# Sample tokens' attention values: probabilities as weights in four column groups, cached values streamed, then a transpose

**Profile.** How to read it: one execution, slowest core, us unless ns; L and a number is a source line. 1 busy time by engine, 2 the same in 40 slices (tenths; PEclk the granted TensorE clock), 3 DMA queues, 4 the chain that set the end, 5 groups by cost and what they waited for, 6 DMA issues and landing times.

```text
span 2581.3 us, 37222 instructions
## 1 busy us (share of the span) xinstructions
PE 2426.8 (94%) x15244; PEld 1504.9 (58%) x15244; DVE 1393.5 (54%) x2515; ACT 1045.3 (40%) x1336; POOL 831.1 (32%) x509
## 2 busy tenths in 40 slices
PE   6996768999999897999999999999999999999999
PEld 3442446664694675777777777677754444444444
DVE  5234264536434599665858575210016767776774
ACT  5445522225314223445656565644422323332332
POOL 3323111112103212333232323233346565566500
PEclk9997766789869998999999999999999999999999
DMA  4422225421412202333655565663357878888863
GB/s 157 130 75 98 82 62 208 158 102 66 165 64 68 98 1 79 129 133 133 191 166 178 166 192 181 202 221 133 133 198 303 328 297 327 321 334 319 323 232 146
DMA packets 200555, 445.13 MB, mean 172 GB/s; under 512 B 18417, under 2 KB 83970, under 8 KB 192194
## 3 DMA queue, kind: packets, MB, share of 16 engines
q1 hardware_dynamic: 168562, 326.26, 36.7%
q0 software_dynamic: 31824, 116.48, 12.4%
HBM read 358.40 MB, written 84.02 MB: 171 GB/s over the span
## 4 chain that ended last, share of the span: by engine, by line
PE 62%; DMA 16%; DVE 11%; ACT 5%; issue 3%; SPq 1%; POOL 1%; DVEq 0%; ACTq 0%
PE banks L722 26%; PE banks L372 14%; DMA arena<-g_dram 9%; PE banks L762 9%; DMA arena<-u_t 6%; PE banks L696 2%; PE banks L570 2%; PE banks L663 2%; DVE arena L1691 2%; DVE arena L1709 1%; ACT arena L1239 1%; DVE arena L1695 1%; DVE arena L1698 1%; ACT arena L1228 1%; SPq L818 1%
## 5 line engine op out<-in xcount | busy, mean ns | idle before, releaser
L722 PE MATMUL banks<-arena 128*128 128x320 f16 x6144 | 842.0, 300 | 16.0 <-issue 13.7
L722 PEld LDWEIGHTS banks<-arena 128*128 128x128 f16 x6144 | 599.9, 98 | 248.3 <-issue 16.7
L762 PE MATMUL banks<-arena 128*128 128x512 f16 x3072 | 665.6, 380 | 7.5 <-DVE arena L1698 6.7
L762 PEld LDWEIGHTS banks<-arena 128*128 128x128 f16 x3072 | 300.4, 98 | 372.6 <-DVE arena L1698 9.1
L976 POOL TENSOR_TENSOR arena<-arena 128x1024 f16<-128x1024 f32 x128 | 287.6, 2248 | 671.0 <-ACT arena L1231 671.0
L372 PE MATMUL banks<-arena 128*128 128x512 f16 x1632 | 366.8, 388 | 18.6 <-POOL arena L872 11.8
L872 POOL TENSOR_TENSOR arena<-arena 128x2048 f16<-128x2048 f32 x40 | 163.2, 4085 | 424.1 <-ACT arena L1009 423.9
L372 PEld LDWEIGHTS banks<-arena 128*128 128x128 f16 x1632 | 162.1, 100 | 219.0 <-issue 23.5
L1691 DVE TENSOR_TENSOR arena<-arena 128x512 f32<-128x512 f32 x128 | 88.2, 689 | 344.5 <-DMA arena<-g_dram 344.5
L1247 ACT ACTIVATE arena<-arena 128x1024 f16<-128x1024 f32 x128 | 134.7, 1053 | 306.4 <-DMA arena<-v_t 221.8
L970 POOL DMA_INDIRECT arena<-v_t,arena x128 | 168.2, 1314 | 170.5 <-DVE arena L1709 142.0
(11 more groups left out here) (211 smaller groups left out, 2313.9 us busy)
## 6 DMA issues: line engine op xcount, KB each, us to landing
arena<-u_t SPq DMA_DIRECT2D x128, 512.0 KB, 4.0
arena<-v_t SPq DMA_DIRECT2D x128, 512.0 KB, 8.0
g_dram<-arena SPq DMA_DIRECT2D x128, 320.0 KB, 2.4
w_dram<-arena SPq DMA_DIRECT2D x16, 2048.0 KB, 10.0
arena<-w_dram SPq DMA_DIRECT2D x32, 1024.0 KB, 5.2
arena<-g_dram SPq DMA_DIRECT2D x128, 256.0 KB, 9.1
arena<-w_in SPq DMA_DIRECT2D x12, 1024.0 KB, 5.2
arena<-bias_p POOLq DMA_DIRECT2D x32, 256.0 KB, 3.2
```

The lines of the kernel that those rows point to most:

```text
L722: mm = pe.matmul(PS[:, 2 * (n % 2) + i, 0:320], u16[:, n % RING, a, kk, :], b[:, kk, 320 * i:320 * i + 320], start=(kk == 0 and x == 0), s ...
L762: mm = pe.matmul(PS[:, g, :], a16[:, m % YRING, a, t * P:(t + 1) * P], v16[:, m % YRING, b, half * 512:(half + 1) * 512], start=(m == 0 an ...
```

**Old kernel.**

| | before |
|---|---|
| time, median of 3 runs | 2584.77 us (2580.36 to 2588.53) |
| span of the profiled execution | 2581.3 us |
| TensorE busy | 2426.8 us (94%) |
| VectorE busy | 1393.5 us (54%) |
| ScalarE busy | 1045.3 us (40%) |
| GpSimd busy | 831.1 us (32%) |
| chain that ended last, shares | PE 62%, DMA 16%, DVE 11%, ACT 5%; L570 2%, L663 2% |
| 450 to 500 us (self attention) | PE busy 49.49, DVE 27.00, ACT 14.23 us; granted clock 0.80 |
| 690 to 756 us (cross attention) | PE busy 66.00, DVE 14.89, ACT 8.61 us; granted clock 0.59 |

**Reference program.**

```python
def chunk_band_attention_sample(q, k_new, v_new, k_cache, v_cache, rel_bias):   # 8 heads of 64
    ...
    k_all = jnp.concatenate([k_cache.astype(k_new.dtype), k_new], axis=1)       # 512 cached + 16 new frames
    v_all = jnp.concatenate([v_cache.astype(v_new.dtype), v_new], axis=1)
    ...
    p = jax.nn.softmax(scores, axis=-1).astype(v_all.dtype)
    o = jnp.einsum('bhqk,bkhd->bqhd', p, v_all)

def cross_attend(h, mem_k, mem_v, w_cq, g_cq, w_co):                            # 4 heads of 256, 256 memory tokens
    q = rmsnorm((h @ w_cq).reshape(b, t, X_HEADS, X_HEAD_DIM), g_cq)
    s = jnp.einsum('bqhd,bkhd->bhqk', q, mem_k.astype(q.dtype)).astype(jnp.float32) * (X_HEAD_DIM ** -0.5)
    p = jax.nn.softmax(s, axis=-1).astype(q.dtype)
    o = jnp.einsum('bhqk,bkhd->bqhd', p, mem_v.astype(q.dtype)).reshape(b, t, X_WIDTH)
    return o @ w_co
```

**Patch.** The transposed probabilities become the weights, 32 columns at a time in four column groups of TensorE (a pair of heads each in self attention, one head in cross attention), and the cached values are the moving side. The result has (head, token) on the partitions and is copied by ScalarE to a new buffer `ov`; one step later TensorE transposes it (once in self attention, twice in cross attention), and VectorE takes from it the blocks that belong together. The work on a sample unit's output is one step later, and the loads of the next cached values wait for the new product.

```diff
@@ -164,6 +164,7 @@
         PT_sb = at(TM + SM * NEWK, SM, 5, P)
         QB = at(BI, 4, DEC_B, 32)
         vn = at(TM + SM * (NEWK + 640), 2, 512)
+        ov = at(TM + SM * (NEWK + 640) + 1024, 2, 256)
         topif = AR[:, TM:TM + 128].bitcast(F16).rearrange("p (x h k) -> p x h k", x=2, h=PH)
         sg = at(TM + 128, 2, P)
         top_v = at(TM + 1280, NT, 2 * PH, TOPK)
@@ -324,6 +325,9 @@
 
         SMU = spread([("p", h, qt) for qt in range(PT_TILES) for h in range(AH)])
         XU = spread([("p", hp, qt) for qt in range(PT_TILES) for hp in range(2)])
+        def values_key(unit, name, m):
+            return (name + "v" if unit[0] == "s" else name, m)
+
         bias_use = {m: n for n, m in enumerate(m for m, unit in enumerate(SMU) if unit[0] == "p")}
 
         NORMS = {"mix": (0, NT, lambda t: X[:, t, :], hT),
@@ -562,16 +566,20 @@
                     drained(pe, "PT2", m)
                     pe.wait_ge(vc_s[a % 2], 16 * (a // 2 + 1))
                     pe.wait_ge(vn_s[a % 2], 16 * (a // 2 + 1))
-                    ps, done = open_group(pe, ("o", m))
-                    for h in range(AH):
-                        o = 64 * (h % 2)
-                        out = ps[o:o + 64, (h // 2) * DEC_T:(h // 2 + 1) * DEC_T]
-                        for k in range(4):
-                            pe.matmul(out, vc_ring[:, a % 2, k, h * 64:(h + 1) * 64],
-                                      PT_sb[:, m % SM, k, DEC_T * h:DEC_T * (h + 1)], start=(k == 0), stop=False)
-                        mm = pe.matmul(out, vn[0:DEC_T, a % 2, h * 64:(h + 1) * 64],
-                                       PT_sb[0:DEC_T, m % SM, 4, DEC_T * h:DEC_T * (h + 1)], start=False, stop=True)
+                    ps, done = open_group(pe, ("ov", m))
+                    for k in range(5):
+                        rows = P if k < 4 else DEC_T
+                        for p in range(4):
+                            c = slice(p * P, (p + 1) * P)
+                            rhs = vc_ring[:, a % 2, k, c] if k < 4 else vn[0:DEC_T, a % 2, c]
+                            mm = pe.matmul(ps[32 * p:32 * p + 32, 0:P], PT_sb[0:rows, m % SM, k, 32 * p:32 * p + 32],
+                                           rhs, start=(k == 0), stop=(k == 4), tile_position=(0, 32 * p))
                     mm.then_inc(done, 1)
+
+            def att_turn(m):
+                drained(pe, "ov", m)
+                ps, done = open_group(pe, ("o", m))
+                pe.transpose(ps[:, 0:P], ov[:, SMU[m][1] % 2, 0:P], ident).then_inc(done, 1)
 
             for m in range(len(SMU) + 3):
                 if m < len(SMU):
@@ -580,6 +588,8 @@
                     att_probs(m - 2)
                 if m >= 3:
                     att_values(m - 3)
+                if m >= 4 and SMU[m - 4][0] == "s":
+                    att_turn(m - 4)
             for t in range(NT):
                 drained(pe, "ogT", t)
                 for m, (kind, a, qt) in enumerate(SMU):
@@ -644,7 +654,7 @@
             def x_values(m):
                 kind, a, qt = XU[m]
                 drained(pe, "xPT", m)
-                ps, done = open_group(pe, ("xo", m))
+                ps, done = open_group(pe, ("xo" if kind == "p" else "xov", m))
                 if kind == "p":
                     if m == 0:
                         for u in range(8, 10):
@@ -658,11 +668,19 @@
                                                PT_sb[:, m % SM, 2 * i + k, :], start=(k == 0), stop=(k == 1))
                 else:
                     pe.wait_ge(mvc_s[a % 2], 16 * (a // 2 + 1))
-                    for j in range(2 * XH):
-                        for k in range(2):
-                            mm = pe.matmul(ps[:, j * DEC_T:(j + 1) * DEC_T], mvc_ring[:, a % 2, k, j * P:(j + 1) * P],
-                                           PT_sb[:, m % SM, k, 32 * (j // 2):32 * (j // 2) + DEC_T],
-                                           start=(k == 0), stop=(k == 1))
+                    for k in range(2):
+                        for h in range(XH):
+                            mm = pe.matmul(ps[32 * h:32 * h + 32, 0:NMEM], PT_sb[:, m % SM, k, 32 * h:32 * h + 32],
+                                           mvc_ring[:, a % 2, k, h * NMEM:(h + 1) * NMEM], start=(k == 0),
+                                           stop=(k == 1), tile_position=(0, 32 * h))
+                mm.then_inc(done, 1)
+
+            def x_turn(m):
+                drained(pe, "xov", m)
+                ps, done = open_group(pe, ("xo", m))
+                for half in range(2):
+                    mm = pe.transpose(ps[:, half * P:(half + 1) * P], ov[:, XU[m][1] % 2, half * P:(half + 1) * P],
+                                      ident)
                 mm.then_inc(done, 1)
 
             for m in range(len(XU) + 3):
@@ -672,6 +690,8 @@
                     x_probs(m - 2)
                 if m >= 3:
                     x_values(m - 3)
+                if m >= 4 and XU[m - 4][0] == "s":
+                    x_turn(m - 4)
             for t in range(NT):
                 for m, (kind, a, qt) in enumerate(XU):
                     if (qt == t and kind == "p") or (kind == "s" and t == NT - 1):
@@ -926,7 +946,7 @@
                         full(pool, "s", m)
                         load_keys(b + 2)
                 if m >= 3 and SMU[m - 3][0] == "s" and SMU[m - 3][1] + 2 < DEC_B:
-                    full(pool, "o", m - 3)
+                    full(pool, "ov", m - 3)
                     load_values(SMU[m - 3][1] + 2)
 
             full(pool, "s", len(SMU) - 1)
@@ -939,7 +959,7 @@
                 pool.dma_start(mvc_ring[:, b % 2, :, :], mv_c[b]).then_inc(mvc_s[b % 2], 16)
 
             for b in range(2):
-                full(pool, "o", SMU.index(("s", DEC_B - 2 + b, 0)))
+                full(pool, "ov", SMU.index(("s", DEC_B - 2 + b, 0)))
                 load_memkeys(b)
                 load_memvalues(b)
             for u in range(12, 15):
@@ -949,7 +969,7 @@
                     full(pool, "xs", m)
                     load_memkeys(XU[m][1] + 2)
                 if m >= 3 and XU[m - 3][0] == "s" and XU[m - 3][1] + 2 < DEC_B:
-                    full(pool, "xo", m - 3)
+                    full(pool, "xov", m - 3)
                     load_memvalues(XU[m - 3][1] + 2)
             full(pool, "xs", len(XU) - 1)
             split(15)
@@ -1154,16 +1174,24 @@
             def probs_out(m):
                 kind, a, qt = SMU[m]
                 if m >= SM:
-                    full(act, "o", m - SM)
+                    full(act, *values_key(SMU[m - SM], "o", m - SM))
                 copy_out(PT_sb[:, m % SM, 0:(qt + 1 if kind == "p" else 4), :], "PT", m)
                 if kind == "s":
                     copy_out(PT_sb[0:DEC_T, m % SM, 4, :], "PT2", m)
+
+            def values_out(units, name, m, width):
+                b = units[m][1]
+                if b >= 2:
+                    full(act, name, units.index(("s", b - 2, 0)))
+                copy_out(ov[:, b % 2, 0:width], name + "v", m)
 
             for m in range(len(SMU) + 2):
                 if m < len(SMU):
                     softmax_exp(m)
                 if m >= 2:
                     probs_out(m - 2)
+                if m >= 3 and SMU[m - 3][0] == "s":
+                    values_out(SMU, "o", m - 3, P)
                 if m >= len(SMU):
                     full(act, "s", len(SMU) - 1)
                     split_half(11, m - len(SMU))
@@ -1198,8 +1226,10 @@
                     x_exp(m)
                 if m >= 2:
                     if m >= SM + 2:
-                        full(act, "xo", m - 2 - SM)
+                        full(act, *values_key(XU[m - 2 - SM], "xo", m - 2 - SM))
                     copy_out(PT_sb[:, (m - 2) % SM, 0:(4 if XU[m - 2][0] == "p" else 2), :], "xPT", m - 2)
+                if m >= 3 and XU[m - 3][0] == "s":
+                    values_out(XU, "xo", m - 3, 2 * P)
             full(act, "xs", len(XU) - 1)
             for u in (15, 16):
                 for h in range(2):
@@ -1503,16 +1533,25 @@
                     o = 64 * (a % 2)
                     put_halves(mixT, slice(o, o + 64), a // 2, slice(qt * P, (qt + 1) * P), ps[o:o + 64, 0:P], free)
                 else:
-                    put_halves(mixT, slice(0, P), slice(0, 4), slice(SEQ + DEC_T * a, SEQ + DEC_T * (a + 1)),
-                               ps[:, 0:64].rearrange("p (c t) -> p c t", c=4), free)
+                    cols = slice(SEQ + DEC_T * a, SEQ + DEC_T * (a + 1))
+                    for par in range(2):
+                        rows = slice(64 * par, 64 * par + 64)
+                        src = ps[rows, 0:P].rearrange("p (c par t) -> p par c t", c=4, par=2)[:, par]
+                        if par == 0:
+                            link(dve, dve.tensor_copy(mixT[rows, 0, 0:4, cols], src), dve_step)
+                            dve.tensor_tensor(mixT[rows, 1, 0:4, cols], src, mixT[rows, 0, 0:4, cols], ALU.subtract)
+                        else:
```

(16 more changed lines are left out.)

**Estimate beforehand.** TensorE was taken to set the pace in both attention stages. Self attention's 44 us less 6 us, and cross attention's 24 us, gave 38 + 24 = 62 us saved: 2522 us, between 2502 and 2546 us.

**Effect.** The edit saved 4.1% of the run time.

The kernel after takes 2487.43 us (median of 4 runs, 2481.62 to 2488.88) and the kernel before 2586.65 us (4 runs, 2580.36 to 2590.8). The ratio is 0.9594, with a 95% interval of 0.9567 to 0.9622: faster by about 4%, where 2522 us was predicted and 2502 us was the lower end of the range.

What follows compares the result with a forecast made beforehand.

Steps and rivals of the forecast that it cites:

- In both attention stages TensorE sets the pace: Both attention stages: TensorE busy 49.49 of 50 us between 450 and 500 us, cached values' matmuls the chain's largest share.
- The old cost: Sample units' old value matmuls: 7.4 to 10.3 us a unit in self attention, about 44 us for all eight in cross attention.
- The new cost in self attention: Self attention's 20 new value matmuls over 128 columns: 2 to 2.8 us a unit, plus 0.2 to 0.3 us for the transpose.
- The 64 ns: Time of one of the scores' 16 entries, used to price self attention's new value matmuls.
- Cross attention's 1.02 us: Cross attention's new values: eight matmuls shaped like its scores, in four column groups, 1.02 us a unit.
- the transposes (0.37 us for two): Cross attention: two transposes take 0.37 us, making 1.4 us a unit with the values at full clock.
- The groups do not overlap: Both stages' new values: some 9 us a self-attention unit, 7 us a cross-attention unit; about 2605 us; chance of slower 0.03.
- Self attention saves about 5.5 us a unit, 44 us: Self attention: new values save about 5.5 us a unit, 44 us, before some is given back.
- cross attention saves 28 us on TensorE: Cross attention: new values save 28 us of TensorE time, before load limits.
- 6 us of self attention's gain given back: Self attention: 6 us of the saving returns, as VectorE's some 10 us per four units becomes nearly as long as TensorE.
- Loads allow a cross-attention unit every 5.5 to 6 us: Cross attention: two 1 MB loads per unit allow one unit every 5.5 to 6 us, so 24 us are counted.

**Why the prediction was right in direction and wrong in size.**

The main cause of the gain is the form in which the sample units' values were computed, with a weight load for every 16 moving columns, on the engine that set the pace of both stages. It cost TensorE in two ways, about equally. The matmuls themselves took long: in self attention the eight units' values took 67.4 us (7.4 to 10.3 us each) and take 13.5 us (1.36 to 2.45 us each); in cross attention they took 44 us (3.48 to 6.64 us each) and take 9 us (1.00 to 1.46 us each). And the form drew the granted clock down, for the values and for everything around them, which the prediction left out: the clock rose from 0.73 to 0.93 in self attention and from 0.63 to 0.93 in cross attention. Of the 90.0 us that the two stretches lost, 18 to 24 us in cross attention are the clock's by measurement, and about 28 us in self attention by an estimate. The time fell by 99.2 us, where 62 us were predicted. A ratio below is a kernel's time over that of the kernel before, and a stretch runs from the first to the last matmul of the sample units' values in self attention, and from their first scores to their last values in cross attention.

**"In both attention stages TensorE sets the pace", and the values are on the chain.** Right. TensorE was busy 138.6 of 140.2 us in self attention's stretch, and all 66.00 us between 690 and 756 us in cross attention, and the two stretches account for 90.0 of the 94.2 us between the profiled spans. With the change in self attention alone the kernel took 2528.88 us (ratio 0.9769), with all of it 2487.43 us (0.9594).

**The old cost, read as 7.4 to 10.3 us a unit in self attention and 44 us in all in cross attention.** Right. In cross attention the pace is not set by the streaming. At the full clock a cross-attention unit's 16 matmuls with 128 columns of weights, 32 entries of the trace since each float32 matmul runs as two, took 3.48 us, 109 ns an entry, and 3.57 us when they streamed 128 columns instead of 16; at the lower clock they took 6.64 us, 208 ns an entry. The Trainium skill, TensorE: Matmul & The Clock Gate, section on LDWEIGHTS, has a weight load at its number of columns over 1.2, an estimated 107 ns for 128; the 109 ns at the full clock agree. In self attention the number of weight columns does not give the cost: with 64 columns the entries took 71 ns over 128 rows and 105 ns over 16 rows, where by that section 64 columns would be an estimated 53 ns. The Trainium skill, TensorEngine Tiling (Array Packing), "When to Use Tiling", names the swap of stationary and streaming sides with column tiling for a narrow right side, and this case is an instance of it.

**The new cost in self attention, put at 2 to 2.8 us a unit.** Too high: it is 1.43 us at the full clock, 36 ns for each of 40 entries. The 64 ns came from score matmuls of 256 columns and was taken as a cost per entry; it was the time of the streaming, four groups at once, and with 128 columns it is about half. The forecast was too high by 0.6 to 1.4 us a unit, 5 to 11 us in all. Cross attention's 1.02 us was right (1.04), and so were the transposes (0.37 us for two).

**"The groups do not overlap", the way to a slower kernel.** The groups do overlap: 16 entries with 256 moving columns took 1.04 us in four groups and 3.46 us one after the other. And without them the kernel would not have been slower. With the product still turned round, but all 128 columns of weights at once and no groups, the kernel took 2548.06 us, ratio 0.9836: a unit's self-attention values then take 6.05 us in place of 1.43, cross attention's 3.46 in place of 1.04. The groups with their narrow weights are worth about 61 us of the time (50.8 us in the two stretches), and about 40 us of gain remain without them.

**"Self attention saves about 5.5 us a unit, 44 us" and "cross attention saves 28 us on TensorE".** These are the terms that failed. TensorE's busy time fell by 62.6 us (138.6 to 76.0 us in the stretch) and by 42.2 us (77.9 to 35.7 us). The larger part of the miss is a term put at nothing: only the values' own time was subtracted and every other matmul was left at its old length, though the stages stood at clocks of 0.80 and 0.59 in the windows read. The others gave about 11 us in self attention (62.6 - 53.9 + 2.6, the transposes being new) and about 10 us in cross attention. The rest of the miss is the new values, which were priced too high, about 7 us in self attention and 4 us in cross attention, where part of them was counted at half clock.

In cross attention a prompt unit's scores went from 3.60 to 1.73 us, and a sample unit's from 1.89 us, at the lower clock, to 1.02 us, with no change to them. That this is the clock, and that the clock follows the form of the values' matmuls, was shown by streaming 128 columns past the same weights in place of 16: eight times the columns and no matmul less. In the kernel before, the stretch fell by this from 80.3 to 56.1 us; behind the new self attention it fell from 74.6 to 56.4 us at a clock of 0.97 in place of 0.68, the kernel from a ratio of 0.9769 to 0.9685. The new form on top brings it to 45.2 us. So 18 to 24 us of cross attention's gain are the clock's and 11 us the cheaper matmuls'.

In self attention, over the same stretch of time, the sample scores fell from 13.5 to 9.2 us of busy time and the prompt values from 26.1 to 21.6 us, untouched by the change. The same widening of the old values there raised the clock from 0.73 to 0.93 and took 11.6 us off the stage's other matmuls (71.2 to 59.6 us), which is the 11 us that the change gave; the kernel as a whole got no faster (2600.28 us, ratio 1.0044), since the wider values themselves took 29.1 us more. Of the old values' 67.4 us, eight units at the full clock's 6.3 us (four fifths of a microsecond for each of eight heads) would have been 50 us. That makes some 28 us of self attention's gain an effect of the clock, 11 us on other matmuls, which a run shows, and 17 us on the values, as an estimate.

**6 us of self attention's gain given back, for waits on VectorE.** Right, though a little small: TensorE's idle time in the stretch went from 1.6 to 9.3 us, 7.7 us more, and most of it (6.9 us in place of 0.7 us) stands before the transposes of the probabilities and ends with VectorE. 62.6 - 7.7 = 54.9 us is what the stretch lost.

**Loads allow a cross-attention unit every 5.5 to 6 us, so 24 us are saved.** Too low. The stretch lost 35.1 us (80.3 to 45.2 us). That loads would take back part of what TensorE saves was right, and the part was too small: the forecast has 28 - 24 = 4 us, and TensorE waited 7.3 us for cached values and keys, about what lies between the 42.2 us and the 35.1 us. The stretch moves 273 GB/s in place of 156. The pace of 5.5 to 6 us a unit held only where loads set it: the values of the second to the fifth unit started at 637.0, 643.3, 648.3 and 653.2 us, 6.3, 5.0 and 4.9 us apart, and the other units' 3.4 to 3.7 us apart, so that from the start of the first to that of the last unit's values it was 31 us in place of 65.

Put together, self attention gave 62.6 - 7.7 us and cross attention 42.2 - 7.1 us, 90.0 us where 38 + 24 = 62 us were forecast; the 4.2 us that are left between the profiled spans lie outside the two stretches.

**What to carry to other kernels.**

Where a product has few columns on the moving side, count its cost by the entries and their measured length and not by the columns streamed, and try the other operand as weights: the wide side then streams, and narrow weights can share the array in column groups, at the price of a copy and a transpose. Before subtracting a group's time from a stage, look at the granted clock in that stage and at the length of instructions that the change leaves alone: a form of matmul that comes with a low clock charges every matmul near it, and its removal gives that back too. To tell the two apart, stream more columns past the same weights in a trial run: if the untouched instructions near it get shorter, the clock is part of the cost. Read a cost per entry from entries of the same number of columns, or it may be the streaming time of wider ones.

**What was not expected of the hardware.**

- The clock fell to its lower level while TensorE was busy without a gap: eight entries of the old form went from 0.57 to 0.96 us at 449.8 us in the middle of a unit's values. The Trainium skill, TensorE: Matmul & The Clock Gate, Part 1, has the clock follow how busy the array has been and sets the low state beside idleness; here TensorE's busy time was 77.9 of 81.0 us at a clock of 0.63 with 16 moving columns per weight load, and 51.8 of 56.4 us at 0.97 with 128. The measurement decides: busy time in the profile does not foretell the clock.
- With the old form the clock differs from run to run: the same 1013 entries of self attention took 140.2 us at 0.73 in one run and 157.9 us at 0.62 in another, of kernels that are alike up to the end of that stage.
- Accumulations that mix matmuls over 128 and over 16 rows ran at 128 ns and 180 ns an entry with 64 columns of weights and 128 moving columns, where cross attention's entries over 128 rows alone took 112 ns (3.57 us for 32) with 128 columns of weights. Without column groups the mixed ones took 151 ns (6.05 us for 40). Why was not tried.
